# Gates, branches and queries token-major with 256 moving columns, each turned by TensorE

### Which function is being tuned?

```python
def merge_branches(ys, gates, w_branch, w_out):
    B, T, _ = gates.shape
    g = jax.nn.sigmoid(gates.reshape(B, T, N_BRANCH, D_MODEL))
    proj = jnp.einsum('btne,ned->btnd', jnp.stack(ys, axis=2), w_branch)   # e = 512, d = 1024
    return jnp.sum(g * proj, axis=2) @ w_out

def peer_ffn(h, wq, keys, u, v):          # 8 heads, 128 keys, 16 picks per head
    ...
    q = (x @ wq).reshape(N, PEER_HEADS, 2, PEER_QDIM // 2)
    s = jnp.einsum('nhpd,hpkd->nhpk', q, keys).astype(F32)
    s1, i1 = lax.top_k(s[:, :, 0], PEER_TOPK)
    s2, i2 = lax.top_k(s[:, :, 1], PEER_TOPK)
    ...
    # per token: 128 rows of u dotted with x, gelu, then 128 rows of v summed
```

### Which lines change?

A merge now covers 256 output columns of one tile: tokens are on the partitions, the activations (`hT`, `yT`) are the stationary operand and the weights move, 256 columns at a time, so there are 16 merges for each tile where there were 32. `merged` is token-major; before the output projection TensorE turns it in two groups of four transposes and ScalarE copies the result over `hT`. The queries are made the same way, 512 columns to a bank, copied out, turned and copied again before the scores, and both steps trail the queries by one and two rounds. Sigmoid, product and sum work on 256 columns. The numbers of merges that fill each gap are halved and rounded, and the estimates of the plan are new.

```diff
+PAIRS = KC // 2
+MERGES = [(n, j) for n in MERGE_ORDER for j in range(PAIRS)]
+FIRST_MERGES = MERGES[:(NB - 1) * PAIRS]
...
-    return FIRST_MERGES[len(FIRST_MERGES) - (3 if s % 2 else 6):]
+    return FIRST_MERGES[len(FIRST_MERGES) - (2 if s % 2 else 3):]
...
-    return list(range(4 * half, 4 * half + 4)) if s % 2 and u == 3 else []
+    return [2 * half, 2 * half + 1] if s % 2 and u == 3 else []
...
-MERGE_NEEDS = (2.7, 0.55, 0.3, 0.75 * BLOCK_DMA)
+MERGE_NEEDS = (5.2, 0.9, 0.5, 1.5 * BLOCK_DMA)
...
-    c += later(0, 2) + [("norm", s, 1, 0)] + later(2, 3) + [("norm", s, 1, 1)] + later(3, 4)
-    c += [("head", s, 1)] + later(4, 8) + [("N", s, 2)]
+    c += later(0, 1) + [("norm", s, 1, 0)] + later(1, 2) + [("norm", s, 1, 1)]
+    c += [("head", s, 1)] + later(2, 4) + [("N", s, 2)]
     c += [("q", s, 1, i) for i in range(2)] + [("Y", s, 2)] + [("q", s, 1, i) for i in range(2, 4)]
-    c += later(8, len(MERGES))
+    c += later(4, len(MERGES))
...
-            o.merged = arena[:, d_at:d_at + KC * T].rearrange("p (c t) -> p c t", c=KC)
+            o.merged = arena[:, d_at:d_at + DM * nt].rearrange("p (t d) -> p t d", t=nt)
             o.yA, o.yB, o.yC, o.yD = o.aq, o.bv, o.dq, o.dk[:, 0:nt, :]
             o.ys = [o.yA, o.yB, o.yC, o.yD]
             o.yT = [o.qTA, o.bu.rearrange("p t d -> p (t d)").rearrange("p (b t) -> p b t", b=4), o.qTC, o.qTD]
-            o.sg = kd_flat[:, 0:2 * T].rearrange("p (s k) -> p s k", s=2)
-            o.prod, o.kd_rest = kd_flat[:, 2 * T:3 * T], kd_flat[:, 3 * T:]
+            o.sg = kd_flat[:, 0:2 * BW2].rearrange("p (s k) -> p s k", s=2)
+            o.prod = kd_flat[:, 2 * BW2:3 * BW2] if g else work[:, 2048 + CH * (CD + 1):2048 + CH * (CD + 1) + BW2]
+            o.kd_rest = kd_flat[:, 3 * T:]
...
-                    wb = block(pe, "wb", s, n, j // 4, t).rearrange("p (c n) -> p c n", c=4)
-                    wg = block(pe, "wg", s, n, j // 2, t).rearrange("p (c n) -> p c n", c=KC)
+                    wb = block(pe, "wb", s, n, j // 2, t).rearrange("p (c n) -> p c n", c=4)
+                    wg = block(pe, "wg", s, n, j, t).rearrange("p (c n) -> p c n", c=KC)
                     out = begin("gb", s, n, j, t)
                     for k in range(KC):
-                        pe.matmul(out[:, 0:P], wg[:, k, (j % 2) * P:(j % 2 + 1) * P], o.hT[:, k, cols],
-                                  start=k == 0, stop=k == KC - 1)
+                        pe.matmul(out[:, 0:BW2], o.hT[:, k, cols], wg[:, k, :], start=k == 0, stop=k == KC - 1)
                     for k in range(4):
-                        last = pe.matmul(out[:, T:T + P], wb[:, k, (j % 4) * P:(j % 4 + 1) * P], o.yT[n][:, k, cols],
-                                         start=k == 0, stop=k == 3)
+                        last = pe.matmul(out[:, BW2:2 * BW2], o.yT[n][:, k, cols],
+                                         wb[:, k, (j % 2) * BW2:(j % 2 + 1) * BW2], start=k == 0, stop=k == 3)
                     done(last, "gb", s, n, j, t)
...
                 def output(t):
                     for hf in range(2):
                         yield "out", s, hf, t
-                        pe.wait_ge(sem("merged_ready"), n_of(l, t) + 1)
+                        if hf == 0:
+                            for q in range(2):
+                                pe.wait_ge(sem("merged_half"), 2 * n_of(l, t) + q + 1)
+                                transposes(("mT", s, t, q), [o.merged[:, local(t), (4 * q + i) * P:(4 * q + i + 1) * P]
+                                                             for i in range(4)])
                         out = begin("out", s, hf, t)
                         for q in range(2):
                             wo = block(pe, "wo", s, 2 * hf + q, t).rearrange("p (c n) -> p c n", c=KC)
                             for k in range(KC):
+                                if hf == 0 and q == 0 and k % 4 == 0:
+                                    wait_emptied(pe, "mT", s, t, k // 4)
                                 last = pe.matmul(out[:, q * BW2:(q + 1) * BW2],
-                                                 o.merged[:, k, local(t) * P:(local(t) + 1) * P], wo[:, k, :],
+                                                 o.hT[:, k, local(t) * P:(local(t) + 1) * P], wo[:, k, :],
                                                  start=k == 0, stop=k == KC - 1)
                         done(last, "out", s, hf, t)
                         row_spread(s, t, "g1", hf)
...
+                def query_turned(t, i):
+                    wait_emptied(pe, "q", s, t, i)
+                    at = (i % 2) * 512
+                    transposes(("qT", s, t, i), [o.merged[:, local(t), at + k * P:at + (k + 1) * P] for k in range(4)])
+
+                def scores(t, i):
+                    wait_emptied(pe, "qT", s, t, i)
+                    out = begin("sc", s, t, i)
+                    for k in range(4):
+                        last = pe.matmul(out[:, k * P:(k + 1) * P], choice(t).qTp[:, i % 2, k, :], keysT[:, 4 * i + k, :],
+                                         start=True, stop=True)
+                    done(last, "sc", s, t, i)
...
-                        for j in range(4 * i, 4 * i + 4):
-                            wq = block(pe, "wq", s, j // 2, t).rearrange("p (c n) -> p c n", c=KC)
-                            out = begin("q", s, t, j)
+                        out = begin("q", s, t, i)
+                        for b in range(2):
+                            wq = block(pe, "wq", s, 2 * i + b, t).rearrange("p (c n) -> p c n", c=KC)
                             for k in range(KC):
-                                last = pe.matmul(out[:, 0:P], wq[:, k, (j % 2) * P:(j % 2 + 1) * P], o.hT[:, k, cols],
+                                last = pe.matmul(out[:, b * BW2:(b + 1) * BW2], o.hT[:, k, cols], wq[:, k, :],
                                                  start=k == 0, stop=k == KC - 1)
-                            done(last, "q", s, t, j)
-                        for j in range(4 * i, 4 * i + 4):
-                            wait_emptied(pe, "q", s, t, j)
-                        out = begin("sc", s, t, i)
-                        for k in range(4):
-                            last = pe.matmul(out[:, k * P:(k + 1) * P], choice(t).qTp[:, i % 2, k, :], keysT[:, 4 * i + k, :],
-                                             start=True, stop=True)
-                        done(last, "sc", s, t, i)
+                        done(last, "q", s, t, i)
+                        if i:
+                            query_turned(t, i - 1)
+                        if i >= 2:
+                            scores(t, i - 2)
+                        if i == 3:
+                            query_turned(t, 3)
+                            scores(t, 2)
+                            scores(t, 3)
...
-                    act.activation(o.sg[:, at % 2, 0:P], src[:, 0:P], ACT.Sigmoid).then_inc(sem("sg_ready"), 1)
+                    act.activation(o.sg[:, at % 2, :], src[:, 0:BW2], ACT.Sigmoid).then_inc(sem("sg_ready"), 1)
...
+                def query_turned(t, i):
+                    if i >= 2:
+                        wait_filled(act, "sc", s, t, i - 2)
+                    elif t != ts[0]:
+                        wait_filled(act, "sc", s, ts[0], 3)
+                    copy_out(("qT", s, t, i), choice(t).qTp[:, i % 2, :, :])
+
+                def scores(t, i):
+                    if i == 0 and t == ts[0] and s:
+                        act.wait_ge(sem("idx_ready"), n_of(l, ts[0]))
+                    copy_out(("sc", s, t, i), choice(t).S2[:, 4 * i:4 * i + 4, :])
...
+                        if hf == 0:
+                            for q in range(2):
+                                copy_out(("mT", s, t, q), o.hT[:, 4 * q:4 * q + 4, local(t) * P:(local(t) + 1) * P])
...
+                        copy_out(("q", s, t, i), o.merged[:, local(t), (i % 2) * 512:(i % 2 + 1) * 512])
+                        if i:
+                            query_turned(t, i - 1)
                         if i >= 2:
-                            wait_filled(act, "sc", s, t, i - 2)
-                        elif t != ts[0]:
-                            wait_filled(act, "sc", s, ts[0], 3)
-                        for j in range(4 * i, 4 * i + 4):
-                            copy_out(("q", s, t, j), choice(t).qTp[:, i % 2, j % 4, :], P)
-                        if i == 0 and t == ts[0] and s:
-                            act.wait_ge(sem("idx_ready"), n_of(l, ts[0]))
-                        copy_out(("sc", s, t, i), choice(t).S2[:, 4 * i:4 * i + 4, :])
+                            scores(t, i - 2)
+                        if i == 3:
+                            query_turned(t, 3)
+                            scores(t, 2)
+                            scores(t, 3)
 
                 units = len(c_units(s))
...
-                    cols = slice(local(t) * P, (local(t) + 1) * P)
-                    src = wait_filled(v, "gb", s, n, j, t)[:, T:T + P]
```

(34 more changed lines are left out.)

### What did one profiled run look like?

How to read it: one execution, slowest core, us unless ns; L and a number is a source line. 1 busy time by engine, 2 the same in 40 slices (tenths; PEclk the granted TensorE clock), 3 DMA queues, 4 the chain that set the end, 5 groups by cost and what they waited for, 6 DMA issues and landing times.

```text
span 3316.9 us, 40103 instructions
## 1 busy us (share of the span) xinstructions
PE 2564.6 (77%) x14508; PEld 1608.8 (49%) x14508; DVE 1823.9 (55%) x4672; ACT 484.8 (15%) x1282; POOL 1655.9 (50%) x1540
## 2 busy tenths in 40 slices
PE   7998789699997887877653879879998742776287
PEld 6797557468666766733000128656866540000011
DVE  1332878834267667563469238864318788645701
ACT  2421222321100122110000001232110010000000
POOL 0000247541444454245777765753244477777775
PEclk8899889899998888987767989989999776756599
DMA  9866899888999998899999988978899999999997
GB/s 359 297 236 230 347 415 385 322 318 326 403 386 370 370 415 314 314 358 385 408 361 391 409 330 330 401 286 343 345 397 374 367 374 376 409 409 407 339 409 310
DMA packets 280560, 1187.84 MB, mean 358 GB/s; under 512 B 33144, under 2 KB 36248, under 8 KB 235308
## 3 DMA queue, kind: packets, MB, share of 16 engines
q0 software_dynamic: 221184, 805.40, 62.7%
q1 hardware_dynamic: 51576, 369.79, 28.4%
q10 hardware_dynamic: 7604, 10.08, 0.9%
HBM read 1181.18 MB, written 3.94 MB: 357 GB/s over the span
## 4 chain that ended last, share of the span: by engine, by line
PE 32%; POOL 24%; DVE 20%; DMA 11%; issue 10%; ACT 2%; ACTq 1%; DVEq 0%; SPq 0%; POOLq 0%
POOL rows L2501 24%; PE bank L1101 7%; DMA rows<-in_peer_u,picked 6%; DVE rows L2431 6%; PE bank L1078 5%; PE bank L1374 4%; DMA rows<-in_peer_v,picked 4%; PE bank L1104 4%; PE bank L1416 3%; PE bank L1348 3%; PE bank L1025 1%; PE bank L1067 1%; PE bank L1381 1%; DVE arena L2028 1%; PE bank L1035 1%
## 5 line engine op out<-in xcount | busy, mean ns | idle before, releaser
L2501 POOL DMA_INDIRECT rows<-in_peer_u,picked x768 | 910.1, 1185 | 942.3 <-DVE picked L2431 364.3
L2431 DVE CUSTOM_DVE_ANT_0 rows<-rows,h 128x1024 f32<-128x1024 f32 x768 | 921.3, 1224 | 490.8 <-DMA rows<-in_peer_u,picked 474.4
L2501 POOL DMA_INDIRECT rows<-in_peer_v,picked x768 | 745.6, 971 | 691.0 <-PE bank L1416 474.3
L1416 PE MATMUL bank<-rows,spread 128*32 128x512 f32 x3072 | 778.4, 687 | 248.0 <-DMA rows<-in_peer_v,picked 229.4
L1416 PEld LDWEIGHTS bank<-rows,spread 128*32 128x32 f32 x3072 | 106.1, 114 | 836.9 <-DMA rows<-in_peer_v,picked 699.5
L1078 PE MATMUL bank<-ring,hT 128*128 128x256 f32 x1920 | 470.2, 405 | 20.4 <-ACTq L1691 11.5
L1078 PEld LDWEIGHTS bank<-ring,hT 128*128 128x128 f32 x1920 | 387.4, 206 | 83.2 <-issue 16.0
L1101 PE MATMUL bank<-hT,ring 128*128 128x128 f32 x2944 | 375.6, 282 | 17.0 <-DMA ring<-in_blocks 8.8
L1101 PEld LDWEIGHTS bank<-hT,ring 128*128 128x128 f32 x2944 | 354.4, 197 | 68.4 <-issue 66.5
L2064 DVE TENSOR_TENSOR arena<-bank,arena 128x128 f32<-128x128 f32 x192 | 55.8, 290 | 334.7 <-ACT arena L1570 328.5
L1476 ACT COPY arena<-bank 128x256 f32<-128x256 f32 (+2 forms) x326 | 129.3, 397 | 640.3 <-PE bank L1078 245.5
(11 more groups left out here) (251 smaller groups left out, 2221.1 us busy)
## 6 DMA issues: line engine op xcount, KB each, us to landing
ring<-in_blocks SPq DMA_DIRECT2D x326, 1024.0 KB, 8.5
rows<-in_blocks SPq DMA_DIRECT2D x22, 1024.0 KB, 7.6
rows<-in_peer_u,picked POOLq DMA_INDIRECT x768, 7.5
rows<-in_peer_v,picked POOLq DMA_INDIRECT x768, 7.3
arena<-in_keys ACTq DMA_DIRECT2D x4, 1024.0 KB, 10.6
out<-x SPq DMA_DIRECT2D x3, 512.0 KB, 5.9
states<-in_states ACTq DMA_DIRECT2D x2, 520.0 KB, 7.4
x<-in_x_sample SPq DMA_DIRECT2D x1, 1024.0 KB, 20.1
```

Of the source, the lines that this page charges most:

```text
L1416: last = pe.matmul(bank[EXPERT_BANKS[hf]][at:at + 32, :], spread_w[:, w0:w0 + 32], r[:, hf * 512:(hf + 1) * 512], start=c == 0, stop=c == 31)
L2431: row_used(v.tensor_tensor_reduce(out=r, in0=r, in1=h2[:, local(t), :], scale=1.0, scalar=0.0, op0=ALU.mult, op1=ALU.add, accum_out=act2[: ...
L2501: g.indirect_dma_start(row[m % ROWS], None, flat[kind], bass.IndirectOffsetOnAxis(ap=at, axis=0))\
```

### How fast was the old version?

| | value |
|---|---|
| median of 3 runs | 3337.17 us (3331.78 to 3349.15) |
| the profiled execution | 3318.69 us, span 3316.9 us |
| PE busy | 2564.6 us (77%) |
| PE weight load busy | 1608.8 us (49%) |
| VectorE / ScalarE / GpSimd busy | 1823.9 / 484.8 / 1655.9 us |
| moved by DMA | 1187.84 MB, mean 358 GB/s |
| chain that ended last | PE 32%, POOL 24%, DVE 20%, DMA 11%, issue 10% |
| gate matmuls (L1101) | 375.6 us, 7% of the chain |
| branch matmuls (L1104) | 193.0 us, 4% of the chain |
| query matmuls (L1374) | 168.5 us, 4% of the chain |
| projections (L1078), 256 moving columns | 470.2 us, 5% of the chain |

### What did the forecast say?

TensorE was taken to set the pace where the change acts. Terms of -3, -2.7 and +1.5 gave about -4 us per tile-layer, -25 us over six; about 60% counted, -15 us, so likeliest 3322 us, range 3290 to 3352.

### What happened to the run time?

The kernel now needs 0.62% less time.

The kernel after takes 3315.27 us (median of 12 runs, 3298.53 to 3328.86) where the kernel before takes 3336.22 us beside it (12 runs, 3323.91 to 3349.15): ratio 0.9938, 95% interval [0.9923, 0.9952], 21 us faster. The profiled execution of the kernel before was one of its quick ones (3318.69 us), so the two traces differ by 9 us only, and the size of the gain is that of the timed runs.

A forecast was written before the change was run, and what follows sets the result against it.

The forecast's parts named there:

- Merges: Gates and branches on TensorE: a 256-column merge takes 5.1 to 5.2 us, 0.15 to 0.25 us less a pair, some 3 us per tile-layer.
- The output projection: Ahead of it, two groups of transposes and a copy of 512 columns lose 1.5 us per tile-layer.
- Queries: Query rounds with their scores, four per tile-layer: 9.1 us becomes 8.2 us each, 2.5 to 3 us saved per tile-layer.
- The share on the path: Of -25 us over six tile-layers about 60%, -15 us, counts, as gathers that start earlier soon meet a full DMA.
- the larger lumps: In mLSTM units, wide merges and a new order expose 3 to 5 us in several; about 3360 us, slower chance 0.20.

### Why was the prediction right, and where it was not?

- **Main cause.** The kernel became 21 us faster (ratio 0.9938) because TensorE streams the same columns in half as many instructions. One of 128 moving columns comes every 0.112 us (1.78 us / 16), one of 256 every 0.216 us (3.45 us / 16), so that a merge of 256 columns takes 5.18 us where two of 128 took 5.34 to 5.36. With every wide matmul cut in two again, and all else kept, the kernel took 3340.35 us, ratio 1.0014, some 25 us more. By an estimate from the two rates, a column costs 0.81 ns ((0.216 - 0.112) us / 128) and each instruction about 8 ns beside it (0.112 - 0.104 us). The Trainium skill (TensorE: Matmul & The Clock Gate, Back-to-back issue gap) has the spacing of matmuls as a part that grows with the columns and a fixed one, 2.5 ns at full clock; the trace agrees that there is a fixed part, and for these f32 instructions it is larger, about 8 ns.
- **Merges.** A saving of 0.15 to 0.25 us a pair was predicted; 0.16 to 0.18 us was measured, 15 to 17 us for 96 pairs. The output projection begins 1.0 us later after the last merge, where 1.5 us were predicted. The merges and their turn together brought about 15 us of the kernel's time.
- **Queries.** For each tile 2.5 to 3 us were predicted, from faster matmuls and a hidden wait less the turns, and 2.7 us were measured (36.9 to 34.2 us in the first stage). Of these, 0.9 us is the pace, as cutting the wide matmuls in two gave 35.1 us, and 1.8 us is the hidden wait less the turns. With the queries of before put back the kernel took 3325.96 us, ratio 0.9978, so they brought about 13 us. The loss from the turns was small, as a group of four costs 0.44 us and its copy is hidden.
- **The share on the path was wrong.** The prediction took -4 us a tile, 25 us in all, and counted 60% of it, 15 us, since gathers that start earlier would soon meet a full DMA. In one and the same order the arithmetic brought 28 us, give or take 7 (3345.73 us, ratio 1.0022, with the old arithmetic in the new order, against 0.9938). That is as much as TensorE saved: six tiles of 4.0 us at the last score are 24 us. The attention part sets the start of the next stage, and what it saves there is kept: at gather 960 of 1536 the trace is 21 us ahead of that of the old arithmetic in the same order.
- **The order was wrong in place and in size.** The prediction had the larger lumps as its way to a slower kernel, some 3360 us, by waits in the mLSTM units for their copies. Those did not come: over the whole trace TensorE's matmuls (L1299 before, L1303 after) waited 9.7 us for these copies before and 8.3 us after. But the order did cost, in the last stage: with the order of before there alone, the kernel took 3296.97 us, ratio 0.9886, 17 us less than the kernel after. All twelve wide merges left of the second latent tile stood ahead of the first row of u, where the old plan had ten narrow ones, that is five wide. No later stage follows, so the early end of the attention part is worth nothing there. The rows of u that it held back then came when VectorE had the closing steps of the stage before in the middle of their products, with the DMA at 0.82 from 2620 to 2690 us where the old order keeps it at 0.90. That this order of the last stage costs 17 us is shown by the run; the way it does so is read from the traces.
- So 3322 us was forecast and 3315.27 measured because two errors partly cancel: 13 us too little for the arithmetic (15 against 28), and 7 us for the order left out of the sum (ratio 1.0022 with the old arithmetic; with the new one the order costs 15 to 17 us). That the forecast came so near is luck in this part.

### What carries over to other kernels?

Where TensorE ran without a gap, half as many instructions of twice the width were worth about 3% of that work (5.18 against 5.34 us), even though operands had to be turned for it, as the turns fell between other matmuls and a copied result was used one or two rounds later. The saving on the chain that starts the next stage passed in full; look apart at the last stage, where only what feeds the end counts. When the grain of a filler doubles, compare the planned orders line by line: a plan from estimates can move whole groups past the work that they were to hide.

### What did the runs show of the hardware?

- A transpose of 128 x 128 f32 by TensorE leaves one instruction in the trace and takes 0.11 us in a row of four (0.44 us), while an f32 matmul of 128 columns leaves two and takes 0.22 us. The turn is half the price that its column count suggests.
- Rows of u gathered alone moved at 197 GB/s, a DMA share of 0.57, while VectorE had the closing steps of a stage, residual and norm, in the middle of their products (2620 to 2640 us in the kernel after), and at 365 GB/s, a share of 0.98, when it had hardly anything but the products (2690 to 2740 us). The fullest of 40 slices of the same trace carry 409 to 415 GB/s.
- The clock had no part in the pace: the granted clock in a merge stretch was 1.00 in both kernels (700 to 800 us), its 2.4 GHz level, while the pace went from 0.112 us for 128 columns to 0.216 us for 256. Over the whole trace it was 0.855 before and 0.853 after.
